# Causal mask of a chunked scan: from products on TensorE to a Relu on the log decays and a zero-one factor, with changes in the order of the scan step

## The chip, the cores and the metric

The kernel runs on one NeuronCore of a Trainium2 chip. The metric is the device time of one execution in microseconds. The engines are named as in the profile: PE (TensorE, matmul), DVE (VectorE), ACT (ScalarE), POOL (GpSimd) and SP (SyncE, which here only issues DMAs). PEld is PE's weight load.

## The reference

One inference step of a trunk with two layers. Each layer is a half-step SwiGLU FFN, a mixer, and a second FFN. The mixer holds a Mamba-2 scan in chunks, and the change lies there:

```python
acum = jnp.cumsum(dtc * a_neg.reshape(g, r), axis=2)
xdt = xc * dtc[..., None]
causal = jnp.tril(jnp.ones((chunk, chunk), dtype=bool))[:, :, None, None]
seg = acum[:, :, :, None] - acum[:, :, None, :]
lmat = jnp.exp(jnp.where(causal, seg, -jnp.inf))
cb = jnp.einsum('bcign,bcjgn->bcijg', cc, bc)
y_intra = jnp.einsum('bcijgr,bcjgrp->bcigrp', cb[..., None] * lmat, xdt)
```

`seg` is at most zero where the mask is true, and positive where it is false. The states of the chunks are then chained, and y gets a second part from the state ahead of its chunk. y is multiplied by silu(z), normed and projected.

## The kernel before

The 336 columns of every activation tile are tokens: 64 of the sample (8 sequences of 8 steps), 16 meta tokens and 256 of the prompt. The scan has three chunks of 80, 128 and 128 tokens. Every large product runs as three fp32r products (high by high, high by low, low by high: L1146, L1149, L1150) of 128x128 weights with 336 columns, eight of these triples to a "unit". ACT makes the high part of a unit's weights (L464), POOL the low part (L387), SP loads them two units ahead.

All orders are written out by hand, one instruction stream for each engine, with semaphores between them. A layer goes through the first FFN, the eight B and C tiles (`conv` on DVE, `silu_xbc` on ACT), sixteen steps of the scan (`ssd_step`; one tile of 128 channels, two heads, each; four steps share a group's B and C; twelve of the steps stand in a loop, the last four are written out), the rest of the mixer and the second FFN.

**PE's order in a step t** (L1278): the unit of the next x tile (in the bank XS), the chunk states (L1297), the products inside the chunks (L1305), `log_l` for step t+1 (L1256: the log decays of both heads, each followed by a product of the identity with `maskr` that adds 0 or -30000, and two products of `halfr` that spread the decay over the channels), a wait for the states of the sample, the unit of z, the sample's products (L1323, evicted by ACT as `ysb`), the products with the chained states (L1330, wait for `p_done`), the product that takes `ysb` back (L1333), the update of the sample's states (L1341, which reads `bm`, B set apart by sequence), and the transposes of the next x tile (L1275).

**ACT's order in a step** (L586): a weight split, `exp_l` (L565: Exp in place on the bank of 512 columns, Exp to `eab`, Exp in place on 80x160), `silu_xbc` of the next x tile (L543: two copies and a DMA of the conv rows, the copy of the history for the tile after, two Silus), the eviction `ysb` (L584), a split, Silu of z, `bhi`, a square, the load of the next states, the head rows `rx` (L562), the store of the new states (L612).

**DVE's order in a step** (L898): `conv` of the next x tile (its products L860 and L863 wait for the history copy), the copy of the first chunk's state (L905, behind the waits for the chunk states and for the store of the step before, `so_free`), two pairs of products that chain the states (L910; the second writes into the stored tile `so`), y with the skip (L916), at a group's first step `group_b_apart` (L874), `times_l` (L886, L887: Exp by C times B, `cb`), the gate, `times_dt`, the new states (L945), `blo` (L950).

At the head of the scan ACT runs `exp_l` for step 0 and evicts C times B of the four groups (L623); PE waits for all four at L1403, ahead of the first transposes of x.

Of the kernel before, what the change touches and what calls it, by code (L numbers as in the profile page):

```python
# [22 lines left out]
P = 128  # L23
# [142 lines left out]
def build(nc, x_in, wts, par_in, con_in, own_dram, cst_in, pst_in, ssm_in, y_out, ssm_out, conv_out, pool_out):  # L166
    with ExitStack() as ctx:
# [24 lines left out]
        maskr = sb("maskr", [P, 2 * P], F32R)  # L192
# [125 lines left out]
        l_exp = sem("l_ready")  # L318
        e_exp = sem("decay_per_channel_ready")
# [11 lines left out]
        ys_done = sem("state_products_evicted")  # L331
        y_full = sem("y_products_ready")
# [49 lines left out]
        def _(pool):  # L382
# [48 lines left out]
            for L in range(DEPTH):  # L431
                sum_x(L, 0, 0, 0)
                if L == 0:
                    pool.wait_ge(s_con, 32)
                    pool.tensor_copy(maskr[:, :], own_in[:, 0:2 * P])
                    pool.tensor_copy(identr[:, :], cc(C_ID))
                    pool.tensor_copy(halfr[0:HEAD_DIM, :], own_in[0:HEAD_DIM, 2 * P:4 * P]).then_inc(consts, 1)
                run(L, 2, U0["dt"])
                sum_x(L, U0["dt"], 1, S_X1)
                run(L, U0["dt"] + 2, U0["ssd"] + 1)  # L440
                with pool.Fori(0, N_GROUPS - 1) as g:
                    for j in range(TILES_PER_GROUP):
                        ssd_step(L, TILES_PER_GROUP * g + j, j % 2, False)
                for j in range(TILES_PER_GROUP):
                    ssd_step(L, KI - TILES_PER_GROUP + j, j % 2, j == TILES_PER_GROUP - 1)
                run(L, U0["mix"], U0["f2i"])
                sum_x(L, U0["f2i"], 2, S_X2)
                run(L, U0["f2i"] + 2, UNITS)
# [3 lines left out]
        def _(act):  # L452
# [90 lines left out]
            def silu_xbc(L, c, dst, pair, side, bank, more=True):  # L543
                cv = gb[bank][:, 0:CW - HIST]

                act.wait_ge(xp_in, L * NXBC + c + 1)
                act.wait_ge(cso_free[side], L * (NXBC // 2 * 16) + pair * 16 + 16)
                act.activation(seqs(cso[:, side, 0:SEQS * HIST], HIST), seqs(xp[:, 0:CP], CSTRIDE)[:, :, STEPS:CSTRIDE], ACT.Copy)
                act.activation(cso[:, side, SEQS * HIST:CKEEP], xp[:, CW - HIST:CW], ACT.Copy).then_inc(cso_done, 1)
                act.wait_ge(cso_done, L * NXBC + c + 1)  # L550
                act.dma_start(conv_out[L * NXBC + c, :, :], cso[:, side, :]).then_inc(cso_free[side], 16)
                act.wait_ge(cv_in, L * NXBC + c + 1)
                if more:
                    history(L, c + 1)
                bias = par[:, L, bass.ds(G_CB + c, 1)]
                act.activation(seqs(dst[:, 0:SAMPLE], STEPS), seqs(cv[:, 0:CP], CSTRIDE)[:, :, 0:STEPS], ACT.Silu, bias=bias)
                act.activation(dst[:, SAMPLE:T], cv[:, CP:CW - HIST], ACT.Silu, bias=bias).then_inc(xbc_done, 1)  # L557
# [7 lines left out]
            def exp_l(L, t, q):  # L565
                act.wait_ge(l_full, L * KI + t + 1)
                act.activation(gb[2][:, :], gb[2][:, :], ACT.Exp)
                n0 = CHUNKS[0][1]
                act.activation(eab[:, q, :], gb[3][:, 2 * n0:2 * n0 + T], ACT.Exp).then_inc(e_exp, 1)
                act.activation(gb[3][0:n0, 0:2 * n0], gb[3][0:n0, 0:2 * n0], ACT.Exp).then_inc(l_exp, 1)  # L570
# [9 lines left out]

            def evict_ys(L, t):

                act.wait_ge(ys_full, L * KI + t + 1)
                act.activation(ysb[:, :], kb[2][:, 0:P], ACT.Copy).then_inc(ys_done, 1)  # L584

            def ssd_step(L, t, q, pair, rows, last, g_next=None):  # L586

                if not last:
                    ahead(L, "ssd", 1 + 2 * q, 2 * t - 2 * q)
                    exp_l(L, t + 1, 1 - q)  # L590
                    silu_xbc(L, 2 * N_GROUPS + t + 1, xs[:, 1 - q, :], pair, 1 - q, XS_BANK, rows)
                z = z_at(t, last)
                if not last:
                    evict_ys(L, t)
# [4 lines left out]
                if last:  # L599
                    evict_ys(L, t)  # L600
                act.wait_ge(val_in, L * N_VAL + V_Y + t + 1)
                act.activation(bhi[:, t, :], zb, ACT.Copy, scale=par[:, L, bass.ds(G_SSD + t, 1)]).then_inc(hi_done, 1)
                act.activation(sq[:, 0, :], zb, ACT.Square).then_inc(sq_done, 1)
                if not last:
                    act.wait_ge(st_dec, L * KI + t + 1)
                    load_states(L, t + 1)
# [13 lines left out]

            def evict_cb(L, g):
                act.wait_ge(cb_full, L * N_GROUPS + g + 1)
                act.activation(cb[:, g, :], kb[CB_BANK[g]][:, 0:T], ACT.Copy).then_inc(cb_free, 1)  # L623
# [9 lines left out]
            for L in range(DEPTH):  # L633
# [13 lines left out]
                for c in range(2 * N_GROUPS):  # L647
# [9 lines left out]
                    if c == 2 * N_GROUPS - 1:  # L657
                        act.wait_ge(ss_done, L + 1)
                        head_rows(L, 0)
                        act.wait_ge(cum_full, L + 1)  # L660
                        act.activation(dec[:, :], kb[3][:, 0:2 * DK + SEQS * N_HEADS], ACT.Exp).then_inc(dec_done, 1)
                        exp_l(L, 0, 0)
                        evict_cb(L, 0)
                        evict_cb(L, 1)
# [4 lines left out]
                evict_cb(L, 2)  # L669
                silu_xbc(L, 2 * N_GROUPS, xs[:, 0, :], N_GROUPS, 0, XS_BANK)  # L670
                evict_cb(L, 3)
# [72 lines left out]
        def _(dve):  # L744
# [120 lines left out]

            def group_b(g):
# [31 lines left out]
            def ssd_step(L, t, j, g, g_next, last):  # L898
# [4 lines left out]
                dve.wait_ge(cs_full, kt + 1)  # L903
                dve.wait_ge(so_free, 16 * kt + 16)
                dve.tensor_copy(pst[:, 0, :], kb[3][:, 0:P])  # L905
                dve.drain()
                for c, dst in ((1, pst[:, 1, :]), (2, so[:, SEQS * P:SO])):
# [4 lines left out]
                    if c == 1:  # L912
                        dve.drain()
                ins.then_inc(p_done, 1)
# [5 lines left out]
                if j == 0:  # L920
                    group_b_apart(g)
# [30 lines left out]
                dve.drain()  # L952

            for L in range(DEPTH):
# [63 lines left out]
                for c in range(2 * N_GROUPS):  # L1018
# [3 lines left out]
                    dve.drain()  # L1022
                conv(L, 2 * N_GROUPS, M0["ssd"], XS_BANK)
                dve.wait_ge(dec_done, L + 1)
# [3 lines left out]
                dve.wait_ge(cb_free, L * N_GROUPS + 1)  # L1028
                times_l(L, 0, 0)
                dve.wait_ge(cb_free, (L + 1) * N_GROUPS)  # L1030
# [6 lines left out]
                group_b(0)  # L1037
                with dve.Fori(0, N_GROUPS - 1) as g:
                    for j in range(per):
                        ssd_step(L, per * g + j, j, g, g + (j + 1) // per, False)  # L1040
# [95 lines left out]
        def _(pe):  # L1136
# [28 lines left out]
            def keep_busy(n, bank=0):  # L1165

                for _ in range(n):
                    pe.matmul(gb[bank][:, 0:2 * P], identr[:, :], maskr[:, :], start=True, stop=True)
# [87 lines left out]
            def log_l(L, t):  # L1256
# [3 lines left out]
                for c in (1, 2):  # L1260
                    c0, n = CHUNKS[c]
                    dst = gb[2][:, (c - 1) * 2 * P:c * 2 * P]
                    pe.matmul(dst, lst[:, c0:c0 + n], rx[:, :, c0:c0 + n], start=True, stop=False)
                    pe.matmul(dst, identr[:, :], rep(maskr[:, 0:P], 2, 1), start=False, stop=True)
                dst = gb[3][0:n0, 0:2 * n0]
                pe.matmul(dst, lst[:, 0:n0], rx[:, :, 0:n0], start=True, stop=False)
                pe.matmul(dst, identr[0:n0, 0:n0], rep(maskr[0:n0, P:P + n0], 2, 1), start=False, stop=True)
# [10 lines left out]
            def ssd_step(L, t, q, g, first, last):  # L1278
# [33 lines left out]
                pe.wait_ge(st_landed, 16 * (L * KI + t) + 16)  # L1312
# [4 lines left out]

                if first:
# [265 lines left out]
```

## Time and profile before

| | us |
|---|---|
| median of 3 runs | 2045.92 (2043.33 to 2046.0) |
| the profiled execution | 2041.73 |
| its span, first to last instruction | 2039.9 |
| PE, DVE, ACT, POOL busy | 1963.4, 950.8, 950.9, 1240.2 |
| mean granted clock of TensorE | 0.989 |

The profile gives, for one execution, the busy time of each engine, who waited for whom, the instructions in order of time, and sums over a stretch of time. Times count from the start of the span. A wait is put down to the instruction that ended it. ACT_TABLE_LOAD is an instruction of ACT that stands ahead of some ACTIVATEs and has the line of the ACTIVATE that follows.

### The profile page before, as it was taken

How to read it: one execution, taken by the hardware profiler on the slowest of the kernel's cores; microseconds unless marked ns; L12 is line 12 of the kernel's file. 1: busy time of each engine (PE TensorE's matmuls, PEld its weight loads, DVE VectorE, ACT ScalarE, POOL GpSimd, SP SyncE). 2: the span in 40 equal slices, each digit the busy share in tenths (PEclk: the TensorE clock that was granted, in tenths of full speed). 3: DMA queues.
4: the chain of work that ended last, by engine and by line, in shares of the span. 5: the costliest groups of instructions: out<-in, count | busy, mean ns of one | idle time of the engine just before them, and what ended most of it. 6: DMA issues, size and time to landing. Idle time of an engine off the chain costs nothing.

```text
span 2039.9 us, 39891 instructions
## 1 busy us (share of the span) xinstructions
PE 1963.4 (96%) x13718; PEld 1913.9 (94%) x13718; DVE 950.8 (47%) x1886; ACT 950.9 (47%) x1546; POOL 1240.2 (61%) x555
## 2 busy tenths in 40 slices
PE   7999988999999999999999999899999999999997
PEld 6999988899899998999989999888888999999997
DVE  4222157888636435221052210778786363354422
ACT  4443356767533444333343333666674334444432
POOL 6666753545566665667756677434545666666675
PEclk9999999999999999999999999999998999999999
DMA  4444433444444443444434444334454444424453
GB/s 179 144 139 160 158 93 105 170 156 164 169 147 151 137 145 105 142 143 155 155 106 142 143 161 155 87 119 156 161 172 150 148 150 135 154 96 151 152 168 108
DMA packets 88220, 292.27 MB, mean 143 GB/s; under 512 B 16848, under 2 KB 17872, under 8 KB 88144
## 3 DMA queue, kind: packets, MB, share of 16 engines
q1 hardware_dynamic: 68544, 249.13, 37.3%
q10 hardware_dynamic: 19600, 42.15, 5.8%
q8 instruction: 44, 0.72, 0.1%
q14 instruction: 32, 0.26, 0.1%
HBM read 269.29 MB, written 21.95 MB: 143 GB/s over the span
## 4 chain that ended last, share of the span: by engine, by line
PE 76%; DVE 9%; DMA 4%; DVEq 3%; ACT 3%; issue 3%; POOL 1%; ACTq 0%; SPq 0%; POOLq 0%
PE gb L1146 23%; PE gb L1150 23%; PE gb L1149 23%; DMA ssm_o<-tail 3%; DVE gb L863 1%; POOL wlo L387 1%; ACT ahi L497 1%; DVE alo L790 1%; DVE x L812 1%; PE kb L1341 1%; DMA st<-ssm_in 1%; PE kb L1189 1%; PE kb L1330 1%; DVE gb L860 0%; PE gb L1227 0%
## 5 line engine op out<-in xcount | busy, mean ns | idle before, releaser
L387 POOL TENSOR_TENSOR wlo<-wraw,whi 128x1024 fp32r<-128x1024 f32 x474 | 1139.0, 2403 | 691.5 <-ACT whi L464 643.8
L1146 PE MATMUL gb<-ahi,whi 128*128 128x336 f32 (+1 forms) x2256 | 719.3, 319 | 18.0 <-ACT bc L557 8.3
L1150 PE MATMUL gb<-ahi,wlo 128*128 128x336 f32 (+1 forms) x2256 | 714.2, 317 | 0.0
L1149 PE MATMUL gb<-alo,whi 128*128 128x336 f32 (+1 forms) x2256 | 713.8, 316 | 0.0
L464 ACT ACTIVATE whi<-wraw 128x1024 fp32r<-128x1024 f32 x469 | 489.4, 1051 | 195.9 <-PE gb L1146 146.9
L1146 PEld LDWEIGHTS gb<-ahi,whi 128*128 128x128 f32 x2256 | 426.7, 189 | 25.0 <-ACT bc L557 9.8
L1149 PEld LDWEIGHTS gb<-alo,whi 128*128 128x128 f32 x2256 | 427.0, 189 | 0.0
L1150 PEld LDWEIGHTS gb<-ahi,wlo 128*128 128x128 f32 x2256 | 425.7, 189 | 0.0
L1146 PE MATMUL gb<-bhi,whi 128*128 128x336 f32 (+1 forms) x1240 | 391.0, 315 | 1.1 <-DVE blo L1100 0.7
L1150 PE MATMUL gb<-bhi,wlo 128*128 128x336 f32 (+1 forms) x1240 | 389.0, 314 | 0.0
L1149 PE MATMUL gb<-blo,whi 128*128 128x336 f32 (+1 forms) x1240 | 388.9, 314 | 0.0
L1146 PEld LDWEIGHTS gb<-bhi,whi 128*128 128x128 f32 x1240 | 232.8, 188 | 2.1 <-DVE blo L1100 1.2
L1149 PEld LDWEIGHTS gb<-blo,whi 128*128 128x128 f32 x1240 | 233.2, 188 | 0.0
L1150 PEld LDWEIGHTS gb<-bhi,wlo 128*128 128x128 f32 x1240 | 232.9, 188 | 0.0
L828 DVE TENSOR_TENSOR t_a<-gb,rpre 128x336 f32<-128x336 f32 (+1 forms) x176 | 87.5, 502 | 307.1 <-PE gb L1150 305.7
L843 DVE TENSOR_TENSOR acc<-acc,sq 128x336 f32<-128x336 f32 (+1 forms) x48 | 36.1, 752 | 318.8 <-ACT sq L537 318.8
L519 ACT ACTIVATE bhi<-t_b 128x336 f32 (+3 forms) x88 | 42.3, 481 | 254.7 <-DVE t_b L831 254.5
L537 ACT ACTIVATE sq<-gb 128x336 f32<-128x336 f32 (+1 forms) x48 | 21.6, 449 | 181.8 <-PE gb L1150 181.8
L863 DVE SCALAR_TENSOR_TENSOR gb<-xp,par,gb 128x360 f32<-128x360 f32 x144 | 86.0, 597 | 18.3 <-issue 13.0
L425 POOL TENSOR_TENSOR tail<-st,dec 128x1024 f32<-128x1024 f32 x32 | 61.3, 1916 | 52.9 <-DMA ssm_o<-tail 51.1
L513 ACT ACTIVATE t_b<-t_a 128x336 f32<-128x336 f32 (+1 forms) x88 | 42.4, 482 | 105.1 <-DVE t_a L828 104.5
L833 DVE TENSOR_TENSOR blo<-t_b,bhi 128x336 f32 (+1 forms) x88 | 57.9, 658 | 67.0 <-ACT bhi L519 67.0
(195 smaller groups left out, 2022.9 us busy)
## 6 DMA issues: line engine op xcount, KB each, us to landing
wraw<-wts SPq DMA_DIRECT2D x474, 512.0 KB, 3.3
ssm_o<-tail ACTq DMA_DIRECT2D x32, 576.0 KB, 5.1
st<-ssm_in ACTq DMA_DIRECT2D x32, 512.0 KB, 3.5
x<-x_in ACTq DMA_DIRECT2D x2, 672.0 KB, 5.2
pool_o<-tail ACTq DMA_DIRECT2D x2, 540.0 KB, 4.7
y<-fo ACTq DMA_DIRECT2D x4, 256.0 KB, 2.2
tail<-pst_in ACTq DMA_DIRECT2D x2, 480.0 KB, 4.1
conv_o<-cso ACTq DMA_DIRECT2D x48, 13.5 KB, 2.8
```

Source lines behind the costliest of these rows:

```text
L387: pool.tensor_tensor(wlo[:, s, :], wraw[:, s, :], whi[:, s, :].bitcast(F32), ALU.subtract).then_inc(w_lo, 1)
L425: pool.tensor_tensor(so[:, 0:SEQS * P].rearrange("p (b h d) -> p b h d", b=SEQS, h=2), st[:, :].rearrange("p (b h d) -> p b h d", b=SEQS, ...
L464: act.activation(whi[:, slot, :], wraw[:, slot, :], ACT.Copy).then_inc(w_hi, 1)
L513: act.activation(t_b[:, 2 * q, 0:w], t_a[:, 2 * q, 0:w], ACT.Silu).then_inc(gate_done, 1)
L519: act.activation(bhi[:, 2 * i + q, 0:w], t_b[:, 2 * q + 1, 0:w], ACT.Copy).then_inc(hi_done, 1)
L828: dve.tensor_tensor(t_a[:, r, 0:w], gb[r][:, 0:w], rpre[:, 0:w], ALU.mult).then_inc(g_out, 1)
L833: dve.tensor_tensor(blo[:, 2 * i + q, 0:w], t_b[:, 2 * q + 1, 0:w], bhi[:, 2 * i + q, 0:w].bitcast(F32), ALU.subtract).then_inc(b_done, 1)
L843: dve.tensor_tensor(acc[:, 0:w], acc[:, 0:w], sq[:, j, 0:w], ALU.add).then_inc(sum_done, 1)
L863: ins = dve.scalar_tensor_tensor(cv, xp[:, k:k + n], pcol(L, G_CW + CONV_K * c + k), cv, ALU.mult, ALU.add)
L1146: ins = pe.matmul(gb[bank][:, 0:n], whi[:, slot, w], xh, start=first and j == 0, stop=False)
L1149: pe.matmul(gb[bank][:, 0:n], whi[:, slot, w], xl, start=False, stop=False)
L1150: ins = pe.matmul(gb[bank][:, 0:n], wlo[:, slot, w], xh, start=False, stop=last and j == tiles - 1)
```

## The change

- The mask products leave `log_l`. ACT takes the Relu of minus the log decays in place (so what was positive becomes zero) and then Exp with a factor of -1. There is a wait of ACT on itself in between (`l_clip`). The Exp for `eab` stands between.
- C times B is evicted by DVE, not ACT, and multiplied by `mask01` (1 or 0, made once by POOL from the same input). The evictions stand at other places around the first x tile's `conv` and `times_l` of step 0.
- The first chunk's state is copied by ACT (`first_chunk_state`, ahead of `exp_l`), not DVE. DVE's wait `so_free` moves from ahead of that copy to ahead of the second pair of products.
- `group_b_apart` moves from the middle of a group's first step to the end of the step before, and to the head of the scan for group 0.
- In `silu_xbc` the copy of the history moves from ahead of the two Silus to between them.
- On ACT, `load_states` moves from behind the square to ahead of `bhi`.
- On PE, the wait for the sample's states moves from ahead of the z unit to behind it.
- PE's filler products take `halfr` as operand, not `maskr`.

```diff
-        maskr = sb("maskr", [P, 2 * P], F32R)
+        mask01 = sb("mask01", [P, 2 * P])
@@ POOL
-                    pool.tensor_copy(maskr[:, :], own_in[:, 0:2 * P])
+                    pool.tensor_scalar(mask01[:, :], own_in[:, 0:2 * P], 1.0, 0.0, ALU.add, ALU.max)
@@ ACT, silu_xbc
+                bias = par[:, L, bass.ds(G_CB + c, 1)]
                 act.wait_ge(cv_in, L * NXBC + c + 1)
+                act.activation(seqs(dst[:, 0:SAMPLE], STEPS), seqs(cv[:, 0:CP], CSTRIDE)[:, :, 0:STEPS], ACT.Silu, bias=bias)
                 if more:
                     history(L, c + 1)
-                bias = par[:, L, bass.ds(G_CB + c, 1)]
-                act.activation(seqs(dst[:, 0:SAMPLE], STEPS), seqs(cv[:, 0:CP], CSTRIDE)[:, :, 0:STEPS], ACT.Silu, bias=bias)
                 act.activation(dst[:, SAMPLE:T], cv[:, CP:CW - HIST], ACT.Silu, bias=bias).then_inc(xbc_done, 1)
@@ ACT, exp_l
-                act.activation(gb[2][:, :], gb[2][:, :], ACT.Exp)
                 n0 = CHUNKS[0][1]
+                act.activation(gb[2][:, :], gb[2][:, :], ACT.Relu, scale=-1.0)
+                act.activation(gb[3][0:n0, 0:2 * n0], gb[3][0:n0, 0:2 * n0], ACT.Relu, scale=-1.0).then_inc(l_clip, 1)
                 act.activation(eab[:, q, :], gb[3][:, 2 * n0:2 * n0 + T], ACT.Exp).then_inc(e_exp, 1)
-                act.activation(gb[3][0:n0, 0:2 * n0], gb[3][0:n0, 0:2 * n0], ACT.Exp).then_inc(l_exp, 1)
+                act.wait_ge(l_clip, L * KI + t + 1)
+                act.activation(gb[2][:, :], gb[2][:, :], ACT.Exp, scale=-1.0)
+                act.activation(gb[3][0:n0, 0:2 * n0], gb[3][0:n0, 0:2 * n0], ACT.Exp, scale=-1.0).then_inc(l_exp, 1)
@@ ACT
+            def first_chunk_state(L, t):
+                act.wait_ge(cs_full, L * KI + t + 1)
+                act.activation(pst[:, 0, :], kb[3][:, 0:P], ACT.Copy).then_inc(c0_done, 1)
@@ ACT, ssd_step
                     ahead(L, "ssd", 1 + 2 * q, 2 * t - 2 * q)
+                    first_chunk_state(L, t)
                     exp_l(L, t + 1, 1 - q)
...
-                if not last:
+                if last:
+                    first_chunk_state(L, t)
+                else:
                     evict_ys(L, t)
...
                 act.activation(zb, zb, ACT.Silu).then_inc(gate_done, 1)
                 if last:
                     evict_ys(L, t)
+                else:
+                    act.wait_ge(st_dec, L * KI + t + 1)
+                    load_states(L, t + 1)
                 act.wait_ge(val_in, L * N_VAL + V_Y + t + 1)
...
-                if not last:
-                    act.wait_ge(st_dec, L * KI + t + 1)
-                    load_states(L, t + 1)
@@ ACT: evict_cb and its calls leave
-            def evict_cb(L, g):
-                act.wait_ge(cb_full, L * N_GROUPS + g + 1)
-                act.activation(cb[:, g, :], kb[CB_BANK[g]][:, 0:T], ACT.Copy).then_inc(cb_free, 1)
@@ DVE
+            def evict_cb(L, g):
+                dve.wait_ge(cb_full, L * N_GROUPS + g + 1)
+                n0, bank = CHUNKS[0][1], kb[CB_BANK[g]]
+                dve.tensor_tensor(cb[:, g, n0:T].rearrange("p (c i) -> p c i", c=2), bank[:, n0:T].rearrange("p (c i) -> p c i", c=2),
+                                  rep(mask01[:, 0:P], 2, 1), ALU.mult)
+                dve.tensor_tensor(cb[0:n0, g, 0:n0], bank[0:n0, 0:n0], mask01[0:n0, P:P + n0], ALU.mult).then_inc(cb_free, 1)
@@ DVE, ssd_step
-                dve.wait_ge(cs_full, kt + 1)
-                dve.wait_ge(so_free, 16 * kt + 16)
-                dve.tensor_copy(pst[:, 0, :], kb[3][:, 0:P])
-                dve.drain()
+                dve.wait_ge(c0_done, kt + 1)
...
                     if c == 1:
                         dve.drain()
+                        dve.wait_ge(so_free, 16 * kt + 16)
...
-                if j == 0:
-                    group_b_apart(g)
...
+                if j == TILES_PER_GROUP - 1 and not last:
+                    group_b_apart(g_next)
@@ DVE, head of the scan
+                evict_cb(L, 0)
+                evict_cb(L, 1)
                 conv(L, 2 * N_GROUPS, M0["ssd"], XS_BANK)
+                evict_cb(L, 2)
...
                 clear_acc()
-                dve.wait_ge(cb_free, L * N_GROUPS + 1)
                 times_l(L, 0, 0)
-                dve.wait_ge(cb_free, (L + 1) * N_GROUPS)
+                evict_cb(L, 3)
...
                 group_b(0)
+                group_b_apart(0)
@@ PE, keep_busy
-                    pe.matmul(gb[bank][:, 0:2 * P], identr[:, :], maskr[:, :], start=True, stop=True)
+                    pe.matmul(gb[bank][:, 0:2 * P], identr[:, :], halfr[:, :], start=True, stop=True)
@@ PE, log_l
-                    pe.matmul(dst, lst[:, c0:c0 + n], rx[:, :, c0:c0 + n], start=True, stop=False)
-                    pe.matmul(dst, identr[:, :], rep(maskr[:, 0:P], 2, 1), start=False, stop=True)
+                    pe.matmul(dst, lst[:, c0:c0 + n], rx[:, :, c0:c0 + n], start=True, stop=True)
                 dst = gb[3][0:n0, 0:2 * n0]
-                pe.matmul(dst, lst[:, 0:n0], rx[:, :, 0:n0], start=True, stop=False)
-                pe.matmul(dst, identr[0:n0, 0:n0], rep(maskr[0:n0, P:P + n0], 2, 1), start=False, stop=True)
+                pe.matmul(dst, lst[:, 0:n0], rx[:, :, 0:n0], start=True, stop=True)
@@ PE, ssd_step
                 pe.wait_ge(b_done, L * N_B + KF + t)
-                pe.wait_ge(st_landed, 16 * (L * KI + t) + 16)
...
                 if not last:
                     unit(L, U0["ssd"] + z_at(t, last), slot_of("ssd", z_at(q + 2, last)), Z_BANK, ahi, alo, 0, True, True)
+                pe.wait_ge(st_landed, 16 * (L * KI + t) + 16)
```

## Rows read from the trace of the kernel before

**Rows 1.** The page's first part: busy us, share of the span, instructions.

```profile
PE 1963.4 (96%) x13718; PEld 1913.9 (94%) x13718; DVE 950.8 (47%) x1886; ACT 950.9 (47%) x1546; POOL 1240.2 (61%) x555
```

**Rows 2.** PE's waits: engine, line, releaser: us in total, times, longest us.

```profile
PE gb L1146 <- ACT bc L557: 8.3, 6, 1.6
...
PE kb L1341 <- DVE fo L874: 3.6, 5, 0.9
PE gb L1263 <- ACT rx L562: 2.6, 2, 1.5
```

**Rows 3.** Sums by stretch: us, then PE, PEld, DVE, ACT, POOL busy, PE's clock, DMA, GB/s.

```profile
299.50:322.43 22.93, 20.66 (x142) 20.06 (x142) 19.58 (x42) 14.62 (x39) 11.94 (x5) 1.00 0.41 120
338.45:535.57 197.12, 194.71 (x1727) 180.35 (x1726) 161.86 (x370) 137.20 (x271) 97.39 (x44) 1.00 0.47 160
1348.87:1548.84 199.97, 195.63 (x1727) 180.37 (x1726) 162.59 (x370) 137.65 (x272) 97.33 (x44) 1.00 0.47 159
294.70:298.60 3.90, 3.85 (x24) 3.70 (x24) 3.36 (x8) 3.43 (x8) 2.41 (x1) 1.00 0.02 3
540.80:547.00 6.20, 5.67 (x28) 5.03 (x29) 4.13 (x9) 1.50 (x4) 2.87 (x2) 0.50 0.27 85
```

**Rows 4.** Timeline of PE, step 1 of layer 0: start us, us, instruction, count.

```profile
351.38 0.83 PE L1297 MATMUL kb<-tail,tail 128*128 128x128 f32 x6
...
353.33 0.28 PE L1264 MATMUL gb<-maskr,identr 128*128 128x256 f32 x1
...
353.45 0.24 PE L1266 MATMUL gb<-rx,lst 128*80 128x160 f32 x1
...
358.84 0.35 PE L1333 MATMUL kb<-con,ysb 128*128 128x64 f32 x2
...
364.31 0.83 PE L1297 MATMUL kb<-tail,tail 128*128 128x128 f32 x6
```

**Rows 5.** Timeline of ACT in the same step.

```profile
352.76 1.28 ACT L567 ACT_TABLE_LOAD   x1
354.14 0.58 ACT L567 ACTIVATE gb<-gb 128x512 f32<-128x512 f32 x1
354.63 0.45 ACT L569 ACTIVATE eab<-gb 128x336 f32<-128x336 f32 x1
354.96 0.30 ACT L570 ACTIVATE gb<-gb 80x160 f32<-80x160 f32 x1
...
355.66 0.35 ACTq L551 DMA_DIRECT2D conv_o<-cso  x1
356.15 0.23 ACT L541 ACTIVATE xp<-cst 128x24 f32 x1 [0.65 <-DVE gb L863]
356.39 1.28 ACT L556 ACT_TABLE_LOAD   x1
...
357.90 0.48 ACT L557 ACTIVATE t_b<-gb,par 128x272 f32<-128x272 f32 x1
358.42 0.28 ACT L584 ACTIVATE ysb<-kb 128x128 f32<-128x128 f32 x1
```

**Rows 6.** Timeline of all engines, head of the scan in layer 0.

```profile
328.12 0.60 DVE L860 TENSOR_SCALAR gb<-xp,par 128x360 f32<-128x360 f32 x1
...
331.27 0.69 DVE L886 TENSOR_TENSOR sq<-gb,fo 128x512 f32<-128x512 f32 x1
...
331.87 0.31 DVE L887 TENSOR_TENSOR sq<-gb,fo 80x160 f32<-80x160 f32 x1
...
332.63 0.61 PE L1403 MATMUL kb<-bc,ztile 128*128 128x16 f32 x2 [0.54 <-ACT fo L623]
```

**Rows 7.** Timeline of all engines, last step of layer 0.

```profile
539.38 0.29 DVE L905 COPY fo<-kb 128x128 f32<-128x128 f32 x1 [3.36 <-DMA ssm_o<-tail]
...
540.29 0.47 DVE L910 SCALAR_TENSOR_TENSOR tail<-fo,dec,kb 128x64 f32<-128x64 f32 x2
...
540.82 0.58 PE L1330 MATMUL kb<-bc,fo 128*128 128x128 f32 x1 [3.13 <-DVE tail L910]
```

More of the change, by code:

```diff
@@ L318, in build @@
         l_exp = sem("l_ready")
+        l_clip = sem("minus_l_clipped_at_zero")
         e_exp = sem("decay_per_channel_ready")
@@ L331, in build @@
         ys_done = sem("state_products_evicted")
+        c0_done = sem("first_chunk_state_copied")
         y_full = sem("y_products_ready")
@@ L662, in _ @@
                         exp_l(L, 0, 0)
-                        evict_cb(L, 0)
-                        evict_cb(L, 1)
                     silu_xbc(L, c, bc[:, c, :], c // 2, c % 2, (1 + c) % RING)
@@ L668, in _ @@
                 load_states(L, 0)
-                evict_cb(L, 2)
                 silu_xbc(L, 2 * N_GROUPS, xs[:, 0, :], N_GROUPS, 0, XS_BANK)
-                evict_cb(L, 3)
                 head_rows(L, 1)
```

## The prediction

> **What bounds the kernel now.** I read the engine shares first [rows 1]: PE is busy for 96% of the span, so the question is where PE stands still and whether an edit takes work off PE or makes it wait. The list of PE's waits [rows 2] gives the places near this change: B/C tiles that wait for ACT's Silu, the B blocks of the sample (L874) and the head rows rx. The sums by stretch [rows 3] give the scan: the first fifteen of its sixteen steps take 197.12 us in layer 0 and 199.97 us in layer 1. Then one step is read line by line on PE [rows 4] and on ACT [rows 5]. It begins with the chunk states (L1297) at 351.38 and the next begins at 364.31: 12.93 us, with PE never idle in between. Fifteen such steps are 193.95 us, so 3.2 and 6.0 us of waits are in the two layers.
>
> The two engines meet twice in a step. PE ends log_l, ACT starts Exp 2.76 us into the step (354.14), goes on through the conv rows and two Silus, and evicts ysb at 358.42 to 358.70; PE uses ysb at L1333, 7.46 us into the step (358.84). ACT has only 0.14 us in hand there. Each step has two table loads of 1.28 us. The one ahead of Exp runs at 352.76, before log_l is done, and costs nothing. The one ahead of Silu (356.39) lies on that chain.
>
> **The change, part by part.**
>
> Masks off PE. Three products a step go. A 256-column one takes 0.12 us of PE's line (353.33 to 353.45 [rows 4]), the 160-column one by its columns 0.08: 0.12 + 0.12 + 0.08 = 0.32, taken as 0.31. This is on PE's own line: log_l is done 0.31 earlier, and everything that waits for nothing else follows. Over 30 steps it is 9.3 us.
>
> Relu on ACT. Two Relus of the shapes of L567 and L570 come between log_l and the Exps. No row shows a Relu. The nearest are the Exps of the same tiles: from one start to the next 0.49 us for 512 columns, and 0.30 for 160 [rows 5]. At least 0.5 together, at most 0.9; I take 0.79, since the load behind them waits for the second one's end. The new wait on l_clip lies under the eab Exp, which doesn't need it.
>
> The table load. In the rows a load stands only ahead of an Exp that follows Silu or a Silu that follows Exp; Copies run after either without one (L584 behind Silu, L541 behind Exp). Relu has no row. If it is like Copy, the load stands behind the two Relus, that is behind the wait for log_l, and its 1.28 us are no longer hidden. If Relu is bound to Exp's table, the load goes first and stays hidden. Bounds 0 and 1.28; I take 1.28, as Relu is nearer to Copy. By the Trainium skill, page ScalarE: Activation LUTs, section "Table sets: the hidden batching unit", relu is one of the cheap functions that sit in every set, which speaks for 1.28 and against this change; no row here shows it.
>
> So, from the step's start: Relu 2.45; second Relu 2.94 to 3.24; load 3.25 to 4.53; eab Exp 4.55; large Exp 4.88 (+0.33); small Exp 5.37 (+0.49). Before it stood at 3.58, so +1.79. The conv DMA was issued 0.70 after it: 6.07 to 6.42. The Silu load follows at 6.44, because the history copy no longer stands ahead of it; the second Silu comes 1.51 after the load's start (356.39 to 357.90), plus 0.13 for the history copy that now stands between the Silus (0.23 less an overlap of 0.1): 8.08. Its end less the usual overlap is 8.46, ysb takes 0.28: 8.74. PE starts 0.06 after its releaser (540.76 to 540.82 [rows 7]): L1333 at 8.80. Without ACT it could start at 7.46 - 0.31 = 7.15. PE stands 1.65 us, and the step is 12.93 - 0.31 + 1.65 = **14.27 us**. The next log_l moves with PE, so this repeats and nothing catches up. The first chunk's copy (0.28 us) lies ahead of log_l's end, under the wait.
>
> Fifteen steps: 214.05 us, +16.93 in layer 0 and +14.08 in layer 1, **+31.0**. The waits of 3.2 and 6.0 us are already taken as gone in this: group_b_apart moves out of the group's first step to the end of the step before (it then stands ahead of a conv whose result ACT doesn't need before 7.7), the states' wait moves behind the z unit, and so_free moves behind the first two chain products. What those free is time in which PE now waits for ysb anyway. load_states moves ahead of bhi and sq on ACT: it waits there for POOL's st_dec, and bhi, sq and rx are queued behind it; if POOL were late, b_done would be too. The earlier transfer makes that unlikely, and I cost it at nothing.
>
> Head of the scan, per layer. evict_cb moves from ACT to DVE, two products each; bounds 0.3 and 0.7 from L887 and L886 [rows 6], taken 0.6 (no row of this shape). Two of them stand ahead of the conv of the first x tile, which has a longer wait anyway: the history for it stood before the Silu load and now stands behind load and first Silu, 1.5 us later, as ACT comes straight from Exps there and the load isn't hidden. L860 goes from 328.12 to 329.6; times_l follows 3.15 later as before, plus evict_cb(2): 333.4; its two products 0.85, evict_cb(3) 0.6: 334.8. PE's L1403 waits for that and stood at 332.63. **+2.2 a layer, +4.4**; bounds 0 and 2.5.
>
> B/C tiles. There the Silu's load, no longer behind the history copy, can run before the conv is done, which shortens PE's waits of 8.3 us [rows 2]. But PE then only comes sooner to log_l(0), which waits for rx, and rx hangs on DVE, busy 19.58 of 22.93 us up to there in one line of convs [rows 3]. The wait of 2.6 grows by what the 8.3 shrinks. Taken 0, bounds -8.3 and 0.
>
> Last step of a layer. PE waits 3.13 us for the chained states; DVE waited for the DMA of ssm_o, then copied and made two pairs of products: 1.44 us from the copy to L1330 [rows 7]. Now one pair stands behind the DMA: 0.47 + 0.06. That is 0.9 a layer, **-1.8** for both; bounds 0 and -2.9 (all of the 1.44).
>
> The rest (mask01 made once, halfr as the filler's operand) is nothing.
>
> **Sum.** 31.0 + 4.4 - 1.8 = +33.6 us. The profiled execution took 2041.73 us with a span of 2039.9; this gives 2075.3. The median of the runs is 4.19 above it, so 2045.92 + 33.6 = **2079.5 us**.
>
> **The rivals.**
>
> (a) The load stays hidden and the change pays. Mechanism: Relu takes the Exp load with it, ahead of log_l. It decides at one point: the load must begin before 2.45 - 1.28 = 1.2 us into the step. For it: a load is placed by the instruction that needs it, and today it does run there. Against it: Copies need none. Then small Exp 3.96, ysb done 7.33, L1333 7.39, a stall of 0.24 and a step of 12.86: 192.9 a layer, -4.2 and -7.1; with 4.4 - 1.8 that is -8.7: 2037 us. Chance 0.08.
>
> (b) The clock falls in the new stalls. In the last step, after 3.13 us without work, the granted clock was 0.50 for 6.20 us; in the B/C tiles, after waits of about 1.5 us, it stayed at 1.00 [rows 3]. 1.65 is near the latter. If it fell, 3.1 us in each of 30 steps: 2079.5 + 93 = 2172. Chance 0.04.
>
> (c) A load costs more where it is exposed. The next ACTIVATE starts 0.02 after a load's end here (356.39 + 1.28 to the Silu), so the rows give 1.28. If one more load were needed a step, for Relu itself, it is 30 x 1.28 = 38: 2118. Chance 0.02. The same page, "What ACT_TABLE_LOAD costs", has 1.28 us and a drain of 1.38 on top; by it the sum would be 41 higher. The rows show no such drain, so its chance is inside (c).
>
> (d) ACT's chain is shorter by the 33.6 / 30 = 1.1 us a step that the sum ends at, for reasons no row shows, and gain and loss cancel: 2046. Chance 0.03.
>
> **How the numbers follow.** My forecast has 0.83. Its own range: -0.3 us a step for shorter Relus and handoffs (-9), no loss at the head (-4.4), part of the 8.3 (-4) at one end; +0.3 a step (9) and more at the head at the other: 2061 to 2093. (a) is left out below, (b) and (c) above, so 2061 to 2093 holds about 0.8. Runs of this kernel can't tell less than 0.2% (4 us) from no change. Faster 0.08, within 0.2% 0.03, slower 0.89.
>
> **What would show it.** Right: an ACT_TABLE_LOAD between the second Relu and the eab Exp; PE's longest wait in the scan is L1333 for ysb, 30 times about 1.6 us; steps of about 14.3 us; no wait left for the B blocks; L1403 later by 2 us. Wrong: the load at the step's start, or ysb done before 7.2 us into the step, or a clock under 1.00 in the steps.

## The result, and the profile after

The changed kernel takes 2089.98 us (median of 4 runs, 2089.75 to 2090.16); the kernel before took 2045.96 us beside it. The ratio is 1.0218, 95% interval 1.02 to 1.0235: slower by 44 us. The forecast was 2079.5, in a range of 2061 to 2093. The profiled execution took 2089.75 us with a span of 2088.0; against the profiled one of before that is +48.0 in time and +48.1 in span. The sum of the prediction was made on that basis, so its +33.6 is short by 14.5 (by 10.5 between the medians: the profiled execution of before was 4.2 faster than the median of its kernel).

PE's part of the page (busy us, share of the span, instructions) answers [rows 1], and the list of PE's waits (releaser, us in total, times, longest us) answers [rows 2]:

```profile
PE 1979.6 (95%) x13622; PEld 1928.0 (92%) x13622; DVE 944.3 (45%) x1870; ACT 972.5 (47%) x1634; POOL 1243.3 (60%) x555
```

```profile
PE kb L1345 <- ACT ysb L594: 45.3, 32, 1.5
...
PE kb L1415 <- DVE fo L877: 5.7, 2, 3.2
PE gb L1160 <- ACT bc L559: 5.2, 5, 1.4
...
PE kb L1342 <- DVE tail L920: 3.5, 2, 1.8
...
PE gb L1277 <- ACT rx L564: 3.1, 2, 1.8
```

A new wait stands on top: L1345 for ysb (L1333 before), 45.3 us, in every step. The wait for the B blocks is gone, the B/C tiles (L1160) wait 5.2 instead of 8.3, rx (L1277) 3.1 instead of 2.6, and the head has a new wait, L1415 for DVE's products.

PE did 96 instructions less, three in each of 32 steps, and yet shows 16 us more of busy time. The sums by stretch show where 11 of them are: 6.0 and 5.1 us more in the fifteen steps of the two layers, at a lower clock (us, then PE, PEld, DVE, ACT, POOL busy, PE's clock, DMA, GB/s). The first two answer the layers of [rows 3], the next two are steps 1 and 2 of layer 0, the last lies behind the stall of step 1:

```profile
340.06:562.58 222.52, 200.74 (x1682) 184.37 (x1681) 158.54 (x354) 149.62 (x317) 96.27 (x44) 0.96 0.41 141
1377.30:1599.82 222.52, 200.74 (x1683) 184.36 (x1682) 157.55 (x354) 149.77 (x317) 96.18 (x43) 0.96 0.42 141
354.46:370.38 15.92, 14.41 (x115) 13.32 (x113) 10.29 (x24) 10.98 (x22) 7.49 (x4) 0.89 0.48 172
370.38:384.74 14.36, 12.86 (x114) 11.77 (x113) 10.21 (x23) 9.46 (x21) 5.85 (x3) 1.00 0.34 113
...
365.30:368.40 3.10, 3.10 (x13) 3.10 (x13) 3.10 (x7) 1.81 (x4) 1.34 (x1) 0.50 0.15 42
```

Fifteen steps take 222.52 us in each layer: +25.4 and +22.55, together +47.95, which is nearly the whole difference of 48.1. Most steps are like the second, 14.37 us; the last three of a layer are 0.2 to 0.3 shorter. Ten of the thirty (1, 4, 6, 9, 11 of layer 0, and 2, 4, 7, 9, 12 of layer 1) are like the first, on average 1.53 us longer with the same work, at a lower clock.

PE in step 1 answers [rows 4], ACT in the same step [rows 5]:

```profile
354.46 0.83 PE L1309 MATMUL kb<-tail,tail 128*128 128x128 f32 x6
...
356.37 0.51 PE L1281 MATMUL gb<-rx,halfr 128*128 128x336 f32 x2
...
361.08 0.71 PE L1342 MATMUL kb<-bc,fo 128*128 x4
363.30 0.43 PE L1345 MATMUL kb<-con,ysb 128*128 128x64 f32 x2 [1.51 <-ACT ysb L594]
363.66 1.16 PE L1353 MATMUL kb<-tail,fo 32*128 32x128 f32 x16
...
367.26 0.48 PE L1164 MATMUL gb<-ahi,wlo 128*128 128x336 f32 x1
367.54 0.48 PE L1160 MATMUL gb<-ahi,whi 128*128 128x336 f32 x1
...
369.14 0.31 PE L1163 MATMUL gb<-alo,whi 128*128 128x336 f32 x1
369.30 0.32 PE L1164 MATMUL gb<-ahi,wlo 128*128 128x336 f32 x1
...
370.38 0.83 PE L1309 MATMUL kb<-tail,tail 128*128 128x128 f32 x6
```

```profile
356.91 0.58 ACT L570 ACTIVATE gb<-gb 128x512 f32<-128x512 f32 x1 [1.28 <-PE gb L1281]
357.41 0.27 ACT L571 ACTIVATE gb<-gb 80x160 f32<-80x160 f32 x1
357.69 1.28 ACT L572 ACT_TABLE_LOAD   x1
358.98 0.45 ACT L572 ACTIVATE eab<-gb 128x336 f32<-128x336 f32 x1
359.33 0.59 ACT L574 ACTIVATE gb<-gb 128x512 f32<-128x512 f32 x1
359.85 0.26 ACT L575 ACTIVATE gb<-gb 80x160 f32<-80x160 f32 x1
...
360.98 1.28 ACT L556 ACT_TABLE_LOAD   x1 [0.64 <-ACT cso L551]
...
362.60 0.48 ACT L559 ACTIVATE t_b<-gb,par 128x272 f32<-128x272 f32 x1
...
362.97 0.28 ACT L594 ACTIVATE ysb<-kb 128x128 f32<-128x128 f32 x1
```

Here are the two things that the rest is about. ACT waits 1.28 us for log_l ahead of the first Relu and only then, behind both Relus, loads Exp's table for another 1.28 us. PE is done with L1342 and waits 1.51 us for ysb. Behind that wait the matmuls of the x unit start 0.28 apart (367.26 to 367.54) and later 0.16 (369.14 to 369.30). In the first of these stretches the granted clock is 0.50 (365.30 to 368.40): the lower of TensorE's two clocks, 1.2 instead of 2.4 GHz.

### The profile page after: what moved, and what is told of

Read it like the earlier page. It is cut to its first block, busy times and chain, and to the rows that moved or that the text cites. A ratio compares the mean times of both kernels' runs of the same rounds, so it can differ in the third digit from the quotient of the medians.

```text
span 2088.0 us, 39737 instructions
## 1 busy us (share of the span) xinstructions
PE 1979.6 (95%) x13622; PEld 1928.0 (92%) x13622; DVE 944.3 (45%) x1870; ACT 972.5 (47%) x1634; POOL 1243.3 (60%) x555
## 4 chain that ended last, share of the span: by engine, by line
PE 78%; ACT 7%; DVE 6%; issue 5%; DVEq 1%; POOL 1%; ACTq 1%; DMA 1%; SPq 0%; POOLq 0%
PE gb L1160 23%; PE gb L1164 23%; PE gb L1163 23%; PE kb L1353 2%; POOL wlo L389 1%; DVE gb L868 1%; PE kb L1317 1%; PE kb L1309 1%; ACT ahi L499 1%; DVE alo L795 1%; ACT gb L570 1%; ACT gb L574 1%; PE kb L1287 1%; PE gb L1241 1%; PE kb L1345 1%
## 5 line engine op out<-in xcount | busy, mean ns | idle before, releaser
L1160 PE MATMUL gb<-ahi,whi 128*128 128x336 f32 (+1 forms) x2256 | 725.7, 322 | 12.5 <-ACT bc L559 5.2
L1160 PEld LDWEIGHTS gb<-ahi,whi 128*128 128x128 f32 x2256 | 432.7, 192 | 17.7 <-ACT bc L559 6.8
L1163 PEld LDWEIGHTS gb<-alo,whi 128*128 128x128 f32 x2256 | 432.9, 192 | 0.0
L1164 PEld LDWEIGHTS gb<-ahi,wlo 128*128 128x128 f32 x2256 | 431.5, 191 | 0.0
L1160 PE MATMUL gb<-bhi,whi 128*128 128x336 f32 (+1 forms) x1240 | 391.0, 315 | 1.1 <-DVE blo L1114 0.7
L1160 PEld LDWEIGHTS gb<-bhi,whi 128*128 128x128 f32 x1240 | 232.8, 188 | 2.2 <-DVE blo L1114 1.3
```

The source lines that it names most:

```text
L1160: ins = pe.matmul(gb[bank][:, 0:n], whi[:, slot, w], xh, start=first and j == 0, stop=False)
L1163: pe.matmul(gb[bank][:, 0:n], whi[:, slot, w], xl, start=False, stop=False)
L1164: ins = pe.matmul(gb[bank][:, 0:n], wlo[:, slot, w], xh, start=False, stop=last and j == tiles - 1)
```

## The experiments

The theory was: the exposed load makes the stall of every step, and the stall makes the clock fall in a third of them; the edits themselves (masks off PE, blocks on DVE, waits moved) cost next to nothing. The rivals were: Relu's own time, the new order of the copies, the clock as something unconnected, and a loss that the moves around the masks make. The first four kernels ran beside a kernel before of 2046.98 us, the last four beside one of 2044.84.

**The load put early.** One column is put through Exp at the start of each step, ahead of the wait for log_l; all else is the changed kernel.

```diff
...
                 if not last:
+                    act.activation(warm[:, :], eps[:, 0:1], ACT.Exp)
                     ahead(L, "ssd", 1 + 2 * q, 2 * t - 2 * q)
```

> The changed kernel, with an Exp of one column at the start of each scan step on ACT, so that the table load for Exp runs ahead of log_l as it did before the change; the Relus stay. Theory: the exposed 1.28 us load is what makes PE wait for ysb. Then the small Exp ends about 1.35 us sooner, ysb is done near 7.4 us into the step, PE's wait at its product falls from 1.50 to at most 0.3, the clock stays at 1.00 in the steps, steps take about 13.0 us and the time is about 2035 to 2040 us. Rival: the two Relus, ACT's wait on itself and the copy of the first chunk carry the loss; then the time falls by less than 20 us, to 2070 or more.

2032.96 us, ratio 0.9938 (0.9921 to 0.9954): 57 us less than the changed kernel, under the kernel before, and 2 us under the expected 2035 to 2040. ACT in step 1, then the waits:

```profile
352.49 1.28 ACT L600 ACT_TABLE_LOAD   x1 [1.01 <-DVE tail L956]
...
355.18 0.58 ACT L571 ACTIVATE gb<-gb 128x512 f32<-128x512 f32 x1
...
359.84 0.28 ACT L595 ACTIVATE ysb<-kb 128x128 f32<-128x128 f32 x1
```

```profile
PE kb L1347 <- ACT ysb L595: 3.8, 8, 1.0
```

The load (352.49) is over before log_l is; the step's first Relu starts at 355.18. The wait for ysb falls from 45.3 to 3.8 us, most steps are 12.98 us, and the clock stays at 1.00 in all of them. Both Relus are still there. So the load, by its place, carries the loss. The Relus' own time is what is left: L1347 starts 7.43 us into the step where PE could start it at 7.15 (a listed wait of 0.11), so that the step is 0.05 longer than the 12.93 of before, though PE has 0.31 less to do.

**The stall kept, PE kept busy.** Twelve products whose result nobody reads fill PE's wait; ysb comes as late as before.

```diff
+                if not last:
+                    for _ in range(12):
+                        pe.matmul(kb[3][:, 0:2 * P], identr[:, :], halfr[:, :], start=True, stop=True)
                 pe.wait_ge(ys_done, kt + 1)
```

> The changed kernel, with twelve filler products (256 columns, into a bank that is free there; about 1.4 us) on PE in the place where it waits for ysb. No useful work is added or taken away. Theory: ten of the thirty steps take 1.53 us more than the others because the granted clock falls after the 1.5 us without work. Then with the filler the clock stays at 1.00, all steps take about 14.4 us and the time falls by about 15 us, to 2075. Rival: the clock falls for another reason (the small products around it, or the phase of the steps): then ten steps stay long and the time is 2090 or more.

2074.01 us, ratio 1.0137 (1.012 to 1.0154), 16.0 less than the changed kernel. Fifteen steps of layer 0:

```profile
340.12:554.92 214.80, 213.85 (x1863) 197.79 (x1862) 157.68 (x354) 149.51 (x317) 96.28 (x43) 1.00 0.42 146
```

The clock is 1.00 instead of 0.96 and the ten long steps are gone (14.36 to 14.40 each, the last three of a layer 14.02 to 14.16), while ysb comes no sooner. Ten times 1.53 is 15.3 us: the clock's part is separated from the stall's. The long steps come from PE standing idle in the stall, not from something else that happens there.

**The history copy back ahead of the Silus.**

```diff
-                act.activation(seqs(dst[:, 0:SAMPLE], STEPS), seqs(cv[:, 0:CP], CSTRIDE)[:, :, 0:STEPS], ACT.Silu, bias=bias)
                 if more:
                     history(L, c + 1)
+                act.activation(seqs(dst[:, 0:SAMPLE], STEPS), seqs(cv[:, 0:CP], CSTRIDE)[:, :, 0:STEPS], ACT.Silu, bias=bias)
```

> The changed kernel, with the history copy ahead of the Silus again. Theory: the copy behind the load costs about 1.5 us at the head of each layer's scan, and its move bought 0.14 us in a scan step and nothing in the B and C tiles, where PE's shorter waits come back as a longer wait for the head rows. Then the head is about 1.5 us shorter per layer, steps 0.14 longer, the waits of the B and C tiles rise from 5.2 to about 8.3 us, and the time is within 4 us of the changed kernel's 2090. Rival: the move pays in the B and C tiles; then the time rises to 2093 or more.

2095.56 us, ratio 1.0243 (1.0226 to 1.026), 5.6 more than the changed kernel: outside the 4 expected, and in the rival's range of 2093 or more.

```profile
PE kb L1345 <- ACT ysb L594: 49.8, 32, 1.7
...
PE gb L1160 <- ACT bc L559: 8.7, 6, 1.9
```

The B/C tiles wait 8.7 us again, as before the change; so the new place of the copy is what shortened them by 3.5. At the head the wait for DVE falls from 5.7 to 3.1. These two nearly cancel. The steps lose 0.15 each (stall 1.65, step 14.52), and 12 of 30 instead of 10 are long, one of them (the first of layer 0) by 3.1 instead of 1.5 us. So the rival's number came, but in the steps and not, as it said, in the B/C tiles. The order of the copies is no cause of the loss; it helps a little.

**The mask products back, the other moves kept.** PE makes the three masking products again and ACT plain Exps; the factor at the eviction of C times B, its place on DVE and every moved wait stay.

```diff
...
-                act.activation(gb[2][:, :], gb[2][:, :], ACT.Relu, scale=-1.0)
-                act.activation(gb[3][0:n0, 0:2 * n0], gb[3][0:n0, 0:2 * n0], ACT.Relu, scale=-1.0).then_inc(l_clip, 1)
+                act.activation(gb[2][:, :], gb[2][:, :], ACT.Exp)
...
-                    pe.matmul(dst, lst[:, c0:c0 + n], rx[:, :, c0:c0 + n], start=True, stop=True)
+                    pe.matmul(dst, lst[:, c0:c0 + n], rx[:, :, c0:c0 + n], start=True, stop=False)
+                    pe.matmul(dst, identr[:, :], rep(maskr[:, 0:P], 2, 1), start=False, stop=True)
...
```

> The changed kernel, with the mask products on PE and the plain Exp in place again (C times B is still multiplied by zero and one as it is evicted, which changes nothing then); the moves of copy, waits, loads, history and group_b_apart stay. Theory: Relu with the load behind it is the whole loss, and the other moves take away the waits of the scan (3.2 and 6.0 us in fifteen steps) and part of the last step's. Then steps take 12.93 us with the clock at 1.00 and the time is 2033 to 2042 us, under the kernel before. Rival: the moves cost as well (the eviction on DVE, ACT's copy of the first chunk ahead of Exp); then it is 2046 or more.

2030.72 us, ratio 0.9925 (0.9908 to 0.9941): better than the expected 2033 to 2042, 16 us under the kernel before (11.4 between the two profiled executions).

```profile
338.88:532.85 193.97, 193.97 (x1727) 180.48 (x1726) 157.55 (x354) 139.75 (x287) 96.39 (x44) 1.00 0.47 162
1346.21:1540.19 193.98, 193.98 (x1728) 180.49 (x1727) 157.22 (x354) 139.68 (x287) 96.72 (x44) 1.00 0.48 162
```

Every step is 12.93 us and PE waits for nothing in thirty of them: the 3.15 and 5.99 us of waits that the layers of [rows 3] held are gone; another 2.7 are gained from the last step of layer 1 on. So the moves do what they are for, and the part "masks to Relu" alone costs the 59 us from here to the changed kernel.

**The exposed load without a Relu.** The kernel before, with a copy of one column behind the wait for log_l and ahead of Exp.

```diff
                 act.wait_ge(l_full, L * KI + t + 1)
+                act.activation(warm[:, :], eps[:, 0:1], ACT.Copy)
                 act.activation(gb[2][:, :], gb[2][:, :], ACT.Exp)
```

> The kernel before with a copy of one column ahead of the Exp of the log decays, so that ACT's wait for the log decays stands ahead of the copy and the table load of Exp can't run before it. Masks, Exps and everything else are as before, and no Relu is there. Theory: the exposed load alone makes most of the loss. The chain to ysb grows by 1.28 + about 0.1; 0.14 was in hand, so PE stands 1.2 to 1.4 us a step; steps of 14.2 to 14.4 us, with some longer ones where the clock falls: 2085 to 2100. Rival: the Relus' own time and the order of the copies make the loss, and the load finds room elsewhere: under 2060.

2084.61 us, ratio 1.019 (1.0173 to 1.0207), just under the 2085 to 2100 expected. ACT and the layers:

```profile
355.54 0.20 ACT L568 ACTIVATE warm<-eps 128x1 f32<-128x1 f32 x1 [2.10 <-PE gb L1271]
355.75 1.28 ACT L569 ACT_TABLE_LOAD   x1
357.04 0.58 ACT L569 ACTIVATE gb<-gb 128x512 f32<-128x512 f32 x1
```

```profile
338.50:557.68 219.18, 203.90 (x1728) 187.41 (x1727) 163.73 (x370) 139.96 (x288) 96.79 (x44) 0.97 0.42 145
1374.98:1594.30 219.32, 203.94 (x1727) 187.44 (x1726) 163.64 (x370) 139.89 (x288) 95.77 (x43) 0.97 0.44 143
```

In the kernel before, the load ran ahead of log_l's end [rows 5]. A copy of one column, 0.20 us of work, pushes it behind, and 40 us are lost; most steps are 14.27 us and 8 of 30 are long (15.80). This settles the cause from the other side: no Relu is needed for it. A function without a load of its own, first behind the wait, is enough; Copy and Relu are the two that were tried.

**What ends last once the load is hidden.** ACT evicts ysb between its two Silus, on top of the early load.

```diff
...
-                    silu_xbc(L, 2 * N_GROUPS + t + 1, xs[:, 1 - q, :], pair, 1 - q, XS_BANK, rows)
+                    silu_xbc(L, 2 * N_GROUPS + t + 1, xs[:, 1 - q, :], pair, 1 - q, XS_BANK, rows, between=lambda: evict_ys(L, t))
...
-                else:
-                    evict_ys(L, t)
```

> e1_load_early with one more move: ACT evicts ysb between its two Silus instead of after the second. Theory: with the load hidden, what ends last at L1345's place is only ACT's order, 0.11 us late in e1's steps of 12.98; ysb then is ready some 0.5 us sooner, PE waits for nothing in a step, and the step is PE's own work, 12.93 - 0.31 = 12.62 us. 28 steps by 0.36 less plus what the written-out ones lose: 2033 - 9 = about 2024. Rival: something else is as late as ysb (the second Silu, now 0.28 later, which PE needs for the transposes of the next x tile, or DVE's chain), and the time stays at 2031 or above.

2027.66 us, ratio 0.9911 (0.9895 to 0.9928): 5.3 under the early load alone, where 9 were expected. The steps do what was said: most are 12.62 us, 190.11 us in layer 0 where the early load alone had 194.00. Of the 7.8 us that the two layers gain, 4.5 were given back in one place, the last step of layer 1 and the products behind it, and 1.0 in that of layer 0. The same stretch of PE's work in layer 1, first with the early load alone, then with ysb between, and PE's wait in the latter:

```profile
1545.17:1563.33 18.16, 15.65 (x132) 14.70 (x131) 9.57 (x19) 8.51 (x12) 11.13 (x5) 1.00 0.53 185
```

```profile
1537.28:1559.93 22.65, 19.65 (x133) 18.44 (x131) 12.36 (x25) 9.39 (x14) 11.11 (x5) 0.77 0.46 162
...
1541.55 1.23 PE L1346 MATMUL kb<-bc,fo 128*128 128x128 f32 x4 [2.49 <-DVE tail L924]
```

PE reaches the last step sooner, the chained states do not: its wait for them is 2.49 us instead of 1.48, and the clock falls behind it. The longer wait is 1.0 of the 4.5 us, the rest goes with the clock. That the clock stayed up behind the 1.48 may be chance: behind a wait of 1.64 us in the last step of layer 0 the same kernel lost it.

**The head of the scan**, in two kernels: on top of the last one, and with the mask products on PE. The history copy of the first x tile goes ahead of its Silus again, and DVE's third and fourth C times B block stand around that tile's conv.

```diff
...
                 evict_cb(L, 1)
-                conv(L, 2 * N_GROUPS, M0["ssd"], XS_BANK)
                 evict_cb(L, 2)
+                conv(L, 2 * N_GROUPS, M0["ssd"], XS_BANK)
+                evict_cb(L, 3)
...
                 times_l(L, 0, 0)
-                evict_cb(L, 3)
```

> e5_ys_between, and the head of the scan: the history copy for the first x tile goes ahead of the Silus again, for that one tile, and DVE makes the third and fourth C times B block around that tile's conv, ahead of the first head's products. Theory: the wait of 3.2 us at the place of L1415 for DVE in each layer comes from the later conv and from the fourth block in the chain; it falls by 2 to 2.5 us a layer, the time to about 5 below e5, near 2019. Rival: the two blocks only move the wait, since DVE has the same work ahead of the products that PE waits for; then within 2 of e5.

> e4_masks_back (mask products on PE, plain Exps, all other moves kept) with the same head of the scan as e6_head. Theory: the head costs it the same 4 to 5 us: 2030.7 - 5 = about 2026, with steps of 12.93. The difference to e6_head is then what taking three products off PE is worth where the load is hidden: 0.31 us in each of some 30 steps, 7 to 9 us. Rival: the head is no shorter with plain Exps, as ACT reaches the first x tile's copy sooner: within 2 of 2030.7.

2023.51 us with Relu, ratio 0.9893 (0.9876 to 0.9909), and 2026.85 with mask products, ratio 0.9911 (0.9894 to 0.9927). Both gain 4 us from the head, where 4 to 5 were expected. The two lines with a layer of the scan (first Relu, then mask products):

```profile
337.85:527.95 190.10, 189.97 (x1682) 175.95 (x1681) 159.05 (x354) 147.37 (x330) 98.31 (x44) 1.00 0.52 167
```

```profile
338.38:532.36 193.98, 193.98 (x1727) 180.49 (x1726) 157.62 (x354) 139.76 (x287) 97.63 (x44) 1.00 0.48 164
```

Taking the masks off PE is worth 3.88 us in layer 0 (4.65 would be 15 times 0.31), 2.47 in layer 1, and 3.3 in the whole time, less than the 7 to 9 expected. PE again comes too early to the last step, where 0.6 and 2.0 us are given back. Another 1.4 go behind the wait for acc that follows in layer 1: it is 2.13 us in both kernels, but the clock falls only in the version with Relu. The version with Relu, the early load, ysb between the Silus and this head is the fastest here, 21 us under the kernel before.

## Why the prediction was right, and where it was short

The mechanism and the size of the stall were right. That the time lies in the range owes something to luck: its upper end was for 0.3 us more in each step and for more at the head, of which 0.1 a step came, and what filled it was the clock, which rival (b) had put above the range. One of the prediction's own signs of being wrong, a clock under 1.00 in the steps, was seen.

**Relu and the load: right.** Relu needs no load and the load stands behind both: the choice of 1.28 against 0. The number of loads is as before, 30 for the Exps of the log decays and 38 for the Silus of these tiles, 90 in all, so the "one more load" of rival (c) didn't come, and rival (a) falls. The page ScalarE: Activation LUTs of the Trainium skill, "Table sets: the hidden batching unit", states that relu is in every set, and this trace agrees. Of the drain that the section "What ACT_TABLE_LOAD costs" of the same page of the Trainium skill adds, the rows show nothing: the second Relu ends at 357.68, the load runs from 357.69 to 358.97, and the next ACTIVATE starts at 358.98. In the version with the early load, rival (a)'s chain can be read as well: its small Exp starts 3.97 us into the step, where (a) had 3.96.

**The chain: right in the sum.** From the step's start: Relu 2.45 (predicted 2.45), second Relu's end 3.22 (3.24), eab Exp 4.52 (4.55), large Exp 4.87 (4.88), small Exp 5.39 (5.37), second Silu 8.14 (8.08), ysb's end 8.79 (8.74), L1345 8.84 (8.80). The stall by these starts is 8.82 (in most steps) less 7.15, that is 1.67 where 1.65 was predicted; the list's 1.50 counts from the end of the product before. The step is 14.37 and not 14.27. Nearly all of the missing 0.1 is behind the wait: from L1345 to L1353 it is 0.36 (363.30 to 363.66); in the version with ysb between the Silus, where PE doesn't wait there, it is 0.29 (359.96 to 360.25). It isn't the idle time that costs this: with PE kept busy until 0.08 us before ysb it is 0.37 all the same.

```profile
363.34 0.43 PE L1348 MATMUL kb<-con,ysb 128*128 128x64 f32 x2
363.71 1.16 PE L1356 MATMUL kb<-tail,fo 32*128 32x128 f32 x16
```

So a wait that PE has to make at this line costs 0.08 us behind it, also where it is as short as 0.06 us (two steps of layer 0 with ysb between the Silus), and the sum didn't have this.

**The clock: the term that failed.** Rival (b) had 0.04 and all or nothing, 93 us. It came in part: in 10 of 30 steps, at 1.53 us each. The step of the argument that failed is "1.65 is near the latter": the waits of the B/C tiles in which the clock had stayed at 1.00 [rows 3] were taken to stand for every wait of such length. The price was wrong as well: 3.1 was half of the stretch of 6.20 us at 0.50 in [rows 3], while here only some twelve matmuls run slow. 15.3 us, against a shortfall of 14.5; the filled stall measured 16.0. One step of the thirty in the version with the history copy back did pay 3.1.

**The rest.** Of the shortfall, 15.3 is the clock and 1.7 the steps by themselves (0.1 in the normal ones, less in the last three of a layer). Against them, what lies outside the fifteen steps came to +0.2 where +2.6 was forecast (4.4 - 1.8). That this is so near to nothing is a sum of misses. The heads cost 1.6 and about 1.4 where 2.2 each was forecast, the last steps with the products behind them gave 1.3 and 3.3 where 0.9 each was, 2.4 came back behind two waits for acc, where the clock stayed up or was low for less time before, and 0.9 went at the program's end, where y is written. The head: PE's L1415 came late for the reason given, but by 1.3 (333.92 against 332.63) and not 2.2. log_l(0) came 0.5 sooner, and the conv was 0.8 late (328.96 against 328.12) instead of 1.5. Then nine products, instead of seven, ran at the lower clock, so that the first step starts 1.6 later in layer 0 (340.06 against 338.45). The rows answer [rows 6]; DVE's two products for a block take 0.57 from start to start (331.48 to 332.05), taken as 0.6:

```profile
328.96 0.60 DVE L865 TENSOR_SCALAR gb<-xp,par 128x360 f32<-128x360 f32 x1 [1.26 <-ACT xp L543]
...
331.48 0.42 DVE L875 TENSOR_TENSOR fo<-kb,mask 128x256 f32<-128x256 f32 x1
...
332.05 0.34 DVE L787 MEMSET acc<- 128x336 f32 x1
...
333.92 0.61 PE L1415 MATMUL kb<-bc,ztile 128*128 128x16 f32 x2 [3.19 <-DVE fo L877]
```

The B/C tiles were costed at 0, since what they gain the wait for rx or the head takes; their waits fell by 3.1 and the first step still starts later. The last step: one pair of products stands behind the DMA now, 0.53 from it to PE as forecast (answering [rows 7]):

```profile
565.90 0.47 DVE L920 SCALAR_TENSOR_TENSOR tail<-fo,dec,kb 128x64 f32<-128x64 f32 x2 [1.67 <-DMA ssm_o<-tail]
...
566.43 1.04 PE L1342 MATMUL kb<-bc,fo 128*128 128x128 f32 x4 [1.73 <-DVE tail L920]
```

PE waits 1.73 instead of 3.13: 1.4 less in layer 0 where 0.9 was forecast, and in layer 1 1.78 instead of 3.93. The two waits are all of the 3.5 us in the list.

**What the prediction did not weigh** is that the moves alone were worth 16 us (11.4 by the profiled executions). It said rightly that the waits they free would be hidden behind ysb; the kernel with the mask products back shows what they are worth without that stall.

## What to carry to other kernels

A table load stands ahead of the first function that needs it, so a cheap function put first behind a wait takes the load out of its hiding place: look where the load runs today, and if it must stay there, put one column through the function ahead of the wait (57 us here). Put a price on PE's new stalls twice, once for the stall and once for the clock behind it, and don't take one wait that kept the clock for all waits of its length. When each step gets shorter, look for the wait that doesn't: here the last step's chained states took back about half of the gain.

## What the runs showed of the hardware that was not expected

The granted clock fell behind some stalls of a given length and not behind others. In the scan, with the same step around it: 0 of 30 steps where no wait is over 0.5 us (the early load alone), 8 of 30 at a stall of 1.10 (the load exposed without a Relu; one of the eight had 0.85), 10 of 30 at 1.50 (the changed kernel), 12 of 30 at 1.65 (the history copy back). What picks the steps was not tried and stays open. The same holds outside the scan: the wait for acc (L1182 before, L1196 after) was 2.12 us in the one kernel (to 766.39) and 2.13 in the other (to 792.14), with the same work around it. The stretch behind it, first before, then after, and last the stretch behind the same wait of 2.13 us later in the kernel before (to 1781.82):

```profile
766.00:769.00 3.00, 2.60 (x20) 2.42 (x21) 1.17 (x4) 1.21 (x2) 0.45 (x1) 1.00 0.65 223
```

```profile
794.00:797.00 3.00, 3.00 (x16) 3.00 (x15) 1.05 (x3) 0.83 (x1) 2.09 (x1) 0.50 0.17 67
```

```profile
1783.00:1785.00 2.00, 2.00 (x10) 1.81 (x10) 0.26 (x2) 0.89 (x1) 1.03 (x1) 0.55 0.60 229
```

The clock stayed at 1.00 before and fell to 0.50 after, but later in the kernel before it fell as well, so neither the length of the wait nor the kernel decides. A few us so move in places that the change doesn't touch, and a comparison of two kernels carries that; that a shift in time is what moves them is a guess that no run here tests.
